# A diffusion step with an expert mixer: moving the scaling of the down results behind the first low pieces, and the context products ahead in their chunks

## Chip, cores and metric

One core of a Trainium2 chip runs the whole program. The metric is the device time in microseconds (us), median of several runs.

## What is computed

One layer over 1024 latent and 256 context tokens, D = 2048: modulation, attention and pooling mixers, and an expert-choice feed-forward, which is where the change lies:

```python
def expert_choice_ffn(x, w_router, w_gate, w_up, w_down):
    cap = EC_CAPACITY_FACTOR * n // N_EXPERTS          # 128 latent rows, 32 context rows
    aff = softmax(x @ w_router, over the tokens)
    g, idx = lax.top_k(aff, cap)                       # for each of 16 experts
    xs = x[idx]
    hcur = silu(xs @ w_gate) * (xs @ w_up)             # D_EXPERT = 1024
    ys = (hcur @ w_down) * g
    return zeros.at[idx].add(ys)
```

All of it is in float32. Latent rows are multiplied in three products of a high and a low part (h_hi w_hi, h_hi w_lo, h_lo w_hi) in a rounded float32 form. In the down product the 32 context rows are multiplied in full float32 instead.

## The kernel before

The stages run one after the other; the last large one, `experts`, takes from about 2210 to 4070 us. It is a loop over 16 experts e (15 in a hardware loop, the last written out), each of NCH = 12 chunks of weights. Chunks c = 0 to 7 are gate and up weights in turn (G0, U0, G1, U1, ... U3 below), NUP = 8 of them; c = 8 to 11 are the ND = 4 down chunks D0 to D3, each 512 output columns wide. Every chunk is 2 MB, loaded by one DMA that SP issues into one of two places of `e_raw` (c % 2).

A chunk is cut into NP = 4 pieces. For each piece ScalarE writes the high part `e_whi` (`make_hi`, L2080) and VectorE the low part `e_wlo` (`make_lo`, L2167). Both do it one chunk ahead: at step c they make the pieces 0 and 1 of chunk c + 1, then some work of chunk c, then pieces 2 and 3 of chunk c + 1, then possibly more work. Each engine's order is written out by hand in its own `expert(e)`; the engines meet only at semaphores. SP may load chunk c when the low pieces of chunk c - 2 are made (for D2: all of D0 and three of D1), since only then `e_raw` has been read.

TensorE: an up chunk is two halves b of 16 k each (L2318). A down chunk d is 8 k of three matmuls with 512 columns (L2336), `e_h` as the weights; k of D0 needs the h block k, whose low half `h_low` (L2206) VectorE writes. The context rows go by `ctx_rows(e, d)` (L2294): 8 k, spread over four groups of 32 rows of a PSUM bank, read straight from `e_raw`. It waits for all eight h blocks, for the weights of D d, and, for d >= 2, for `scale_ys(e, d - 2)`, which frees the bank. The program before calls `ctx_rows` for d = 0 and 1 at the end of D0, for d = 2 at the end of D1, for d = 3 at the end of D2; each call is ctx0 to ctx3 in the text. After D0 and after D1, `turn_xs` (L2281) transposes the rows gathered for the next expert. The main products of D2 and D3 also wait for the same `scale_ys`.

Because the context products read `e_raw`, low piece 2 of D1 waits for ctx0, piece 3 of D1 for ctx1, piece 3 of D2 for ctx2 and piece 3 of D3 for ctx3 (`ctx_multiplied`).

`scale_ys(e, d)` on VectorE takes the latent result of D d (L2215), adds the four groups of the context result (one copied by ScalarE in `copy_first_part`, L2116, three added in L2220) and scales it (L2223). It runs in step c = NUP + d + 1, the last one after the steps. In the steps of D1 and D2 the next expert's rows are modulated (ScalarE) and split (`build_xs`, L2175, and `ctx_lo`, L2181, VectorE) after piece 3. When all four `scale_ys` are done GpSimd adds the rows to `y_resid` by two indirect DMAs and then gathers the rows of the expert after the next.

Of the kernel before, what the change touches and what calls it, by code (L numbers as in the profile page):

```python
# [42 lines left out]
KF = FE // P  # L43
# [1890 lines left out]
def experts(nc, sem, v):  # L1934
# [9 lines left out]
    NUP = 2 * FE // CW  # L1944
# [33 lines left out]
    with ExitStack() as ctx:  # L1978
# [91 lines left out]
        @block.scalar  # L2070
        def _(act):
            def make_hi(e, c, pieces):
                for q in pieces:
                    if q == 0:
                        act.wait_ge(w_loaded[c % 2], e * (NCH * 8) + (c // 2) * 16 + 16)


                    recut = c % NCH in (0, 1, NUP, NUP + 1)
                    act.wait_ge(piece_used, e * EP + c * NP + (NP if recut else q + 1))
                    nc.scalar.activation(piece(whi, c, q), piece(raw, c, q), ACT.Copy).then_inc(w_hi_made, 1)  # L2080

            def modulate_xs(n, groups):

                for r in groups:
                    act.wait_ge(xs_turned, n * NGR + r + 1)
                    act.wait_ge(xs_made, n * XSTEPS)
                    for i in range(KG):
                        k = r * KG + i
                        last = nc.scalar.activation(tmp[:, r, i, :], ps[:, r, i * CAP_L:i * CAP_L + CAP_L], ACT.Identity,
                                                    bias=addT[:, 0, k:k + 1], scale=mulT[:, 0, k:k + 1])  # L2090
                    last.then_inc(xs_modulated, 1)

            def xs_high(n, groups):
                for r in groups:
                    act.wait_ge(xs_modulated, n * NGR + r + 1)
                    nc.scalar.activation(xs[:, r * KG:r * KG + KG, 0:CAP_L], tmp[:, r], ACT.Copy).then_inc(xs_hi, 1)

            def ctx_high(n):

                act.wait_ge(xs_turned, n * NGR + NGR)  # L2100
                nc.scalar.activation(xs[:, :, CAP_L:CAP], ctxT[:, :, ds(n * CAP_C, CAP_C)], ACT.Copy).then_inc(xs_hi, 1)

            def silu(e, j, b):
                act.wait_ge(sum_read, e * (2 * NUP) + 4 * j + b + 1 + AHEAD)
                nc.scalar.activation(gsum[:, b, :], gsum[:, b, :], ACT.Silu).then_inc(silu_made, 1)

            def h_high(e, j, b):
                act.wait_ge(h_made, e * KF + 2 * j + b + 1 + AHEAD)
                nc.scalar.activation(h[:, 2 * j + b, 0:CAP_L], usum[:, b, 0:CAP_L], ACT.Copy).then_inc(h_hi, 1)

            def copy_first_part(e, d):

                act.wait_ge(ctx_multiplied, e * ND + d + 1)
                if d == 0:
                    act.wait_ge(scattered, e * 32 + FIRST)
                nc.scalar.activation(ys_c[:, d * DW:d * DW + DW], ps[0:CAP_C, 5 + (d % 2) * 2, :], ACT.Copy  # L2116
                                     ).then_inc(first_part_copied, 1)

            def expert(e, last=False):
                for c in range(NCH):  # L2120
                    following = c < NCH - 1 or not last
                    if c > NUP:
                        copy_first_part(e, c - NUP - 1)
                    if following:
                        make_hi(e, c + 1, (0, 1))
                    if c < NUP:
                        j = c // 2
                        if c % 2 == 0:
                            if j:
                                h_high(e, j - 1, 1)  # L2130
                            silu(e, j, 0)
                        else:
                            silu(e, j, 1)
                            h_high(e, j, 0)
                    elif c == NUP:
                        h_high(e, KF // 2 - 1, 1)
                    if following:
                        make_hi(e, c + 1, (2, 3))
                    if c in (NUP + 1, NUP + 2) and not last:
                        modulate_xs(e + 1, TURNS[c - NUP - 1])  # L2140
                        xs_high(e + 1, TURNS[c - NUP - 1])
                        if c == NUP + 2:
                            ctx_high(e + 1)
                copy_first_part(e, ND - 1)

            make_hi(0, 0, range(NP))
            for groups in TURNS:
                modulate_xs(0, groups)
                xs_high(0, groups)
            ctx_high(0)  # L2150
            with act.Fori(0, E - 1) as e:
                expert(e)
            expert(E - 1, True)

        @block.vector
        def _(dve):
# [70 lines left out]
            def expert(e, last=False):  # L2227
                for c in range(NCH):
                    following = c < NCH - 1 or not last
                    if c > NUP:  # L2230
                        scale_ys(e, c - NUP - 1, last)
                    if following:
                        make_lo(e, c + 1, (0, 1))
                    if c < NUP:
                        j = c // 2
                        if c % 2 == 0:
                            if j:
                                h_low(e, j - 1, 1)
                            add_halves(e, j, 0, 0)
                        else:  # L2240
                            add_halves(e, j, 1, 0)
                            multiply(e, j, 0)
                    elif c == NUP:
                        h_low(e, KF // 2 - 1, 1)
                        dve.wait_ge(scattered, e * 32 + FIRST)
                        nc.vector.tensor_copy(aff_l[:], gL[:, ds(e, 1)]).then_inc(affinity_or_ctx_sum, 1)
                        nc.vector.tensor_copy(aff_c[:], gC[0:CAP_C, ds(e, 1)]).then_inc(affinity_or_ctx_sum, 1)
                        dve.wait_ge(affinity_or_ctx_sum, e * SUMS + 2)
                    if following:
                        make_lo(e, c + 1, (2, 3))  # L2250
                    if c < NUP:
                        if c % 2 == 0:
                            add_halves(e, j, 0, 1)
                        else:
                            h_low(e, j, 0)
                            add_halves(e, j, 1, 1)
                            multiply(e, j, 1)
                    elif c in (NUP + 1, NUP + 2) and not last:
                        build_xs(e + 1, TURNS[c - NUP - 1])
                        if c == NUP + 2:  # L2260
                            ctx_lo(e + 1)
                scale_ys(e, ND - 1, last)
# [4 lines left out]
            with dve.Fori(0, E - 1) as e:  # L2267
                expert(e)
            expert(E - 1, True)

        @block.tensor
        def _(pe):
# [26 lines left out]
            def expert(e, last_expert=False):  # L2299
                for c in range(NCH):  # L2300
                    s = c % 2
                    done = e * EP + c * NP + SLOTS
                    if c < NUP:
# [4 lines left out]
                        for b in range(2):  # L2308
# [3 lines left out]
                            for k in range(KD):  # L2312
# [4 lines left out]
                                for w, cols in parts if k < KD - 1 else parts[::-1]:  # L2317
                                    last = nc.tensor.matmul(bank[:, 0:cols], w[:, s, at:at + P], xs[:, k, 0:cols],  # L2318
                                                            start=(k == 0 and w is whi),
                                                            stop=(k == KD - 1 and w is whi))  # L2320
                                if k % 8 == 7:
                                    last.then_inc(piece_used, 1)
                    else:
                        d = c - NUP
# [3 lines left out]
                        for k in range(KF):  # L2328
                            if d == 0:
                                pe.wait_ge(h_lo, e * KF + k + 1)  # L2330
                            if k % 2 == 0:
                                pe.wait_ge(w_lo_made, done + k // 2 + 1)
                            wh, wl = (w[:, s, k * DW:k * DW + DW] for w in (whi, wlo))
                            hh, hl = h[:, k, 0:CAP_L], h[:, k, CAP_L:2 * CAP_L]
                            for i, (x, w) in enumerate(((hh, wh), (hh, wl), (hl, wh))):
                                last = nc.tensor.matmul(bl, x, w, start=(k == 0 and i == 0),  # L2336
                                                        stop=(k == KF - 1 and i == 2))
                            if k % 2 == 1:
                                last.then_inc(piece_used, 1)
                            if d == 0 and k == KF - 1:  # L2340
                                ctx_rows(e, 0)
                                ctx_rows(e, 1)
                            if d in (1, 2) and k == KF - 1:
                                ctx_rows(e, d + 1)
                        if d < 2 and not last_expert:
                            turn_xs(e + 1, TURNS[d], (e + 1) * (2 * NUP))
# [163 lines left out]
```

## Time and profile before

| | us |
|---|---|
| median of 3 runs | 4142.86 |
| lowest and highest | 4140.37, 4151.64 |
| the profiled execution's own time | 4140.37 |
| its span, first to last instruction | 4138.7 |

The profile is of one execution. "Idle before" in brackets is the time its engine stood before an instruction, and behind the arrow what it waited for last. Consecutive like instructions are merged with their count. Matmul ends are modelled and overlap the next start, so the distance of starts tells the rate.

### The profile page before, as it was taken

To read this page: it belongs to the slowest core of one execution; us is meant where nothing else is said; L and a number is where in the kernel's file an instruction comes from. 1 tells how busy PE (TensorE), PEld (TensorE's weight loads), DVE (VectorE), ACT (ScalarE), POOL (GpSimd) and SP (SyncE) were. 2 spreads that over 40 slices of the span, in tenths; PEclk is the share of its full clock that TensorE was granted. 3 is DMA by queue.
4 is the path that set the end of the run, shared out by engine and by line. 5 is a ranking of instruction groups with operands and counts; after the bars stand their busy time and mean duration, and the time that the engine had idled before them with its cause. 6 is when DMAs were issued, how large, how long until landed. Compare 5 with 4: busy or idle time off the path is not lost. (4 is left out here: it accounts for less than half of the span.)

```text
span 4138.7 us, 64036 instructions
## 1 busy us (share of the span) xinstructions
PE 3735.7 (90%) x22936; PEld 3308.2 (80%) x22936; DVE 2547.1 (62%) x4765; ACT 1760.6 (43%) x2654; POOL 506.8 (12%) x517
## 2 busy tenths in 40 slices
PE   8999999999899999999977888988989888988981
PEld 4799999999888888888867777777888777777871
DVE  5655555555566664333247777777777777777774
ACT  3611111111577765111045555555455555555453
POOL 0000000000555651101010000000000000000000
PEclk9999999999999999999988999999999999999996
DMA  9434444344665646554165777677777777677767
GB/s 378 139 126 132 138 141 132 119 137 139 188 180 157 188 138 238 185 184 163 56 264 194 240 226 238 220 237 246 238 233 248 242 231 241 218 233 244 246 216 266
DMA packets 556532, 825.31 MB, mean 199 GB/s; under 512 B 24321, under 2 KB 426145, under 8 KB 544673
## 3 DMA queue, kind: packets, MB, share of 16 engines
q1 hardware_dynamic: 532384, 702.27, 51.3%
q0 software_dynamic: 24064, 121.93, 9.5%
q8 instruction: 53, 0.87, 0.1%
q14 instruction: 31, 0.25, 0.0%
HBM read 717.18 MB, written 108.00 MB: 199 GB/s over the span
## 5 line engine op out<-in xcount | busy, mean ns | idle before, releaser
L2318 PE MATMUL ps<-e_xs,e_whi 128*128 128x320 f32 x4096 | 1096.3, 353 | 79.0 <-DVE e_wlo L2167 71.7
L2167 DVE TENSOR_TENSOR e_wlo<-e_raw,e_whi 128x1024 fp32r<-128x1024 f32 x768 | 903.2, 1219 | 415.6 <-ACT e_whi L2080 350.2
L2318 PE MATMUL ps<-e_xs,e_wlo 128*128 128x160 f32 x4096 | 949.7, 242 | 0.0
L2080 ACT ACTIVATE e_whi<-e_raw 128x1024 fp32r<-128x1024 f32 x768 | 760.9, 1046 | 390.1 <-DMA e_raw<-in_w_down 190.5
L2318 PEld LDWEIGHTS ps<-e_xs,e_whi 128*128 128x128 f32 x4096 | 777.0, 194 | 92.8 <-DVE e_wlo L2167 79.3
L2318 PEld LDWEIGHTS ps<-e_xs,e_wlo 128*128 128x128 f32 x4096 | 793.1, 196 | 0.0
L531 PE MATMUL ps<-hhi,p_whi 128*128 128x428 f32 (+1 forms) x1536 | 382.0, 357 | 8.2 <-DVE p_wlo L463 8.2
L481 DVE SCALAR_TENSOR_TENSOR p_acc<-p_modraw,cT,p_acc 128x256 f32<-128x256 f32 x960 | 386.6, 481 | 0.5 <-DMA p_modraw<-in_w_mod 0.5
L2336 PE MATMUL ps<-e_whi,e_h 128*128 128x512 f32 x1024 | 346.7, 406 | 39.4 <-DVE e_h L2206 34.3
L531 PE MATMUL ps<-hlo,p_whi 128*128 128x428 f32 (+1 forms) x1536 | 382.1, 357 | 0.0
L531 PE MATMUL ps<-hhi,p_wlo 128*128 128x428 f32 (+1 forms) x1536 | 380.0, 356 | 0.0
L411 ACT ACTIVATE p_whi<-p_raw 128x1024 fp32r<-128x1024 f32 x64 | 67.9, 1060 | 600.7 <-DMA p_raw<-in_w_in 598.8
L531 PEld LDWEIGHTS ps<-hhi,p_whi 128*128 128x128 f32 x1536 | 286.7, 188 | 17.0 <-DVE p_wlo L463 8.3
L531 PEld LDWEIGHTS ps<-hhi,p_wlo 128*128 128x128 f32 x1536 | 288.5, 188 | 9.8
L531 PEld LDWEIGHTS ps<-hlo,p_whi 128*128 128x128 f32 x1536 | 289.3, 188 | 7.2
L2336 PEld LDWEIGHTS ps<-e_whi,e_h 128*128 128x128 f32 x1024 | 197.3, 193 | 116.6 <-DVE e_h L2206 40.9
L463 DVE TENSOR_TENSOR p_wlo<-p_raw,p_whi 128x1024 fp32r<-128x1024 f32 x64 | 78.4, 1226 | 285.5 <-ACT p_whi L411 285.5
L1509 PE MATMUL ps<-o_whi,mhi 128*128 128x512 f32 x640 | 249.2, 389 | 0.0
L1509 PE MATMUL ps<-o_whi,mlo 128*128 128x512 f32 x640 | 249.1, 389 | 0.0
L1509 PE MATMUL ps<-o_wlo,mhi 128*128 128x512 f32 x640 | 249.0, 389 | 0.0
L2038 POOL TENSOR_TENSOR e_carried<-ident 128x1 f32<-128x1 f32 x31 | 41.3, 1332 | 1511.5 <-DVE e_ys_c L2223 1510.2
L2294 PE MATMUL ps<-e_raw,e_h_ctx 128*32 128x512 f32 x1024 | 146.8, 710 | 86.2 <-DVE e_ys_c L2223 60.1
(250 smaller groups left out, 5205.2 us busy)
## 6 DMA issues: line engine op xcount, KB each, us to landing
e_raw<-in_w_gate SPq DMA_DIRECT2D x64, 2048.0 KB, 8.2
e_raw<-in_w_up SPq DMA_DIRECT2D x64, 2048.0 KB, 8.2
e_raw<-in_w_down SPq DMA_DIRECT2D x64, 2048.0 KB, 8.2
p_modraw<-in_w_mod SPq DMA_DIRECT2D x128, 512.0 KB, 3.5
m_raw<-in_w_mod SPq DMA_DIRECT2D x16, 2048.0 KB, 13.1
p_raw<-in_w_in SPq DMA_DIRECT2D x64, 512.0 KB, 4.7
o_raw<-in_w_out SPq DMA_DIRECT2D x16, 2048.0 KB, 9.1
projT<-p_out_st POOLq DMA_DIRECT2D x30, 640.0 KB, 3.9
```

Source lines behind the costliest of these rows:

```text
L411: nc.scalar.activation(whi[:, q % RING], raw[:, q % RING], ACT.Copy).then_inc(w_hi_made, 1)
L463: nc.vector.tensor_tensor(wlo[:, q % RING], raw[:, q % RING], whi[:, q % RING].bitcast(F32), ALU.subtract).then_inc(w_lo_made, 1)
L481: ins = nc.vector.scalar_tensor_tensor(out=a, in0=w, scalar=cT[:, kk, c:c + 1], in1=a, op0=ALU.mult, op1=ALU.add)
L531: last = nc.tensor.matmul(ps[:, 3 * b + i, 0:tn], w, h[kk][:, t0:t0 + tn], start=(kk == 0 and j == 0), stop=(kk == KD - 1 and j == 2))
L1509: last = nc.tensor.matmul(ps[:, (m * TPG + t) % BANKS, :], x, w, start=(kk == 0 and j == 0), stop=(kk == KD - 1 and j == 2))
L2038: nc.gpsimd.tensor_tensor(carried[:], ident[:, 0:1], ident[:, 0:1], ALU.add)
L2080: nc.scalar.activation(piece(whi, c, q), piece(raw, c, q), ACT.Copy).then_inc(w_hi_made, 1)
L2167: nc.vector.tensor_tensor(piece(wlo, c, q), piece(raw, c, q), piece(whi, c, q).bitcast(F32), ALU.subtract).then_inc(w_lo_made, 1)
L2294: last = nc.tensor.matmul(ps[part * CAP_C:part * CAP_C + CAP_C, bank, :], h_ctx[:, k, :], raw[:, c % 2, k * DW:k * DW + DW], start=(k < NP ...
L2318: last = nc.tensor.matmul(bank[:, 0:cols], w[:, s, at:at + P], xs[:, k, 0:cols], start=(k == 0 and w is whi), stop=(k == KD - 1 and w is whi))
L2336: last = nc.tensor.matmul(bl, x, w, start=(k == 0 and i == 0), stop=(k == KF - 1 and i == 2))
```

## The change

Three orders are changed, no instruction is added or removed. ScalarE's copy of the first context part, and VectorE's `scale_ys`, of chunk c - 1 move in step c behind the pieces 0 and 1 of chunk c + 1, where they were ahead of them. TensorE's `ctx_rows` for d = 0 and 1 move inside D0, behind k = 3, and those for d = 2 and 3 inside D1 and D2, behind k = 5.

```diff
 # ScalarE
             def expert(e, last=False):
                 for c in range(NCH):
                     following = c < NCH - 1 or not last
-                    if c > NUP:
-                        copy_first_part(e, c - NUP - 1)
                     if following:
                         make_hi(e, c + 1, (0, 1))
                     if c < NUP:
...
                     elif c == NUP:
                         h_high(e, KF // 2 - 1, 1)
+                    else:
+                        copy_first_part(e, c - NUP - 1)
                     if following:
                         make_hi(e, c + 1, (2, 3))
 # VectorE
-                    if c > NUP:
-                        scale_ys(e, c - NUP - 1, last)
                     if following:
                         make_lo(e, c + 1, (0, 1))
                     if c < NUP:
...
                         dve.wait_ge(affinity_or_ctx_sum, e * SUMS + 2)
+                    else:
+                        scale_ys(e, c - NUP - 1, last)
                     if following:
                         make_lo(e, c + 1, (2, 3))
 # TensorE, in the k loop of down chunk d
-                            if d == 0 and k == KF - 1:
+                            if d == 0 and k == 3:
                                 ctx_rows(e, 0)
                                 ctx_rows(e, 1)
-                            if d in (1, 2) and k == KF - 1:
+                            if d in (1, 2) and k == 5:
                                 ctx_rows(e, d + 1)
```

## Rows read from the trace of the kernel before

**Rows 1.** The page: span, and a kind of weight load (count, size, us to landing).

```profile
span 4138.7 us, 64036 instructions
...
e_raw<-in_w_gate SPq DMA_DIRECT2D x64, 2048.0 KB, 8.2
```

**Rows 2.** The timeline of SP's DMA queue: start us, length, what is issued.

```profile
2303.86 0.39 SPq L2017 DMA_DIRECT2D e_raw<-in_w_gate  x1
...
2989.92 0.37 SPq L2017 DMA_DIRECT2D e_raw<-in_w_down  x1
...
3004.36 0.37 SPq L2017 DMA_DIRECT2D e_raw<-in_w_gate  x1
...
3015.28 0.37 SPq L2017 DMA_DIRECT2D e_raw<-in_w_up  x1
...
3035.76 0.37 SPq L2017 DMA_DIRECT2D e_raw<-in_w_up  x1
...
3932.64 0.37 SPq L2017 DMA_DIRECT2D e_raw<-in_w_gate  x1
```

**Rows 3.** The timeline of TensorE, D0 to G0 of one expert.

```profile
2977.58 0.40 PE L2336 MATMUL ps<-e_whi,e_h 128*128 128x512 f32 x1
...
2980.08 0.39 PE L2336 MATMUL ps<-e_whi,e_h 128*128 128x512 f32 x1
...
2985.55 0.50 PE L2336 MATMUL ps<-e_whi,e_h 128*128 128x512 f32 x1 [2.47 <-DVE e_h L2206]
...
2986.44 3.64 PE L2294 MATMUL ps<-e_raw,e_h_ctx 128*32 128x512 f32 x32
...
2996.19 0.39 PE L2336 MATMUL ps<-e_whi,e_h 128*128 128x512 f32 x1
...
3010.86 2.98 PE L2294 MATMUL ps<-e_raw,e_h_ctx 128*32 128x512 f32 x16 [4.04 <-DVE e_ys_c L2223]
...
3021.97 0.41 PE L2318 MATMUL ps<-e_xs,e_whi 128*128 128x320 f32 x1 [1.88 <-DVE e_wlo L2167]
```

**Rows 4.** The timeline of VectorE: an earlier expert's piece, then the same expert.

```profile
2406.49 1.23 DVE L2167 TENSOR_TENSOR e_wlo<-e_raw,e_whi 128x1024 fp32r<-128x1024 f32 x1 [5.32 <-PE ps L2294]
...
2988.52 1.23 DVE L2167 TENSOR_TENSOR e_wlo<-e_raw,e_whi 128x1024 fp32r<-128x1024 f32 x1 [2.92 <-PE ps L2294]
...
2991.29 0.75 DVE L2215 SCALAR_TENSOR_TENSOR e_rows_l<-ps,e_aff_l,e_gate_row 128x512 f32<-128x512 f32 x1
...
2994.23 0.74 DVE L2223 SCALAR_TENSOR_TENSOR e_ys_c<-e_ys_c,e_aff_c,e_gate_row 32x512 f32<-32x512 f32 x1
2999.56 4.63 DVE L2167 TENSOR_TENSOR e_wlo<-e_raw,e_whi 128x1024 fp32r<-128x1024 f32 x4 [4.59 <-ACT e_whi L2080]
3005.71 1.30 DVE L2175 TENSOR_TENSOR e_xs<-e_tmp,e_xs 128x512 fp32r<-128x512 f32 x2 [1.52 <-ACT e_xs L2096]
3007.03 0.75 DVE L2215 SCALAR_TENSOR_TENSOR e_rows_l<-ps,e_aff_l,e_gate_row 128x512 f32<-128x512 f32 x1
...
3028.96 2.34 DVE L2167 TENSOR_TENSOR e_wlo<-e_raw,e_whi 128x1024 fp32r<-128x1024 f32 x2
```

**Rows 5.** The timeline of ScalarE, the same expert: arrivals of D2 and U1.

```profile
2998.47 3.90 ACT L2080 ACTIVATE e_whi<-e_raw 128x1024 fp32r<-128x1024 f32 x4 [9.37 <-DMA e_raw<-in_w_down]
...
3048.58 2.00 ACT L2080 ACTIVATE e_whi<-e_raw 128x1024 fp32r<-128x1024 f32 x2 [6.80 <-DMA e_raw<-in_w_up]
```

**Rows 6.** Waits of the expert stage: us in total, times, longest us.

```profile
PE ps L2294 <- DVE e_ys_c L2223: 60.1, 16, 4.0
...
DVE e_xs L2175 <- ACT e_xs L2096: 25.3, 16, 2.5
...
ACT e_whi L2080 <- DMA e_raw<-in_w_down: 190.5, 46, 9.6
```

**Rows 7.** Stretches: busy us of each engine (and count), TensorE clock, DMA share, GB/s.

```profile
2985.00:2991.00 6.00, 5.45 (x44) 2.41 (x45) 2.68 (x7) 1.37 (x2) 0.00 (x0) 1.00 0.00 1
...
3010.00:3014.00 4.00, 3.14 (x17) 0.84 (x18) 4.00 (x4) 4.00 (x11) 0.00 (x0) 0.70 0.43 137
```

## Prediction

> **What bounds the kernel now.** I read the page first, for the span and the usual time of a weight load, 8.2 us [rows 1]. Its busy shares say little here, since the change touches only the expert stage: 16 experts, each eight up chunks (gate and up weights, G0, U0 to G3, U3) and four down chunks (D0 to D3). So next I took the DMA queue's own timeline, for the period of one expert. The load of G0 was issued at 2303.86 us for the second expert and at 3932.64 for the last, 14 periods apart: 116.3 us each [rows 2]. Then I read one expert's down phase on TensorE, VectorE and ScalarE side by side [rows 3 to 5], and at last the waits of the whole stage, to see that the one expert stands for all [rows 6].
>
> What the reader is to see: each period has one long hole, and it is in the down phase. TensorE reaches the last k of D0, needs the low half of the last h block, and waits 2.47 us until 2985.55. It then does k = 7 and both context products ctx0 and ctx1 (32 records from 2986.44, 3.64 us) [rows 3]. VectorE's third low piece of D1 waits for ctx0 and starts at 2988.52 [rows 4]; its end lets SP issue the load of D2 at 2989.92 [rows 2], and ScalarE sees D2 only at 2998.47, after 9.37 us of idling [rows 5]. In that hole VectorE has only one thing to do, and does it: scale_ys of D0, 2991.29 to 2994.97. From 2999.56 on VectorE is the chain: low pieces of D2, the xs build, scale_ys(1), low pieces of D3, scale_ys(2), low pieces of G0, scale_ys(3) and, from 3028.96, low pieces 0 and 1 of U0, with a single idle stretch of 1.52 us between 2999.56 and 3028.96 [rows 4]. The loads of G0 (3004.36), U0 (3015.28) and U1 (3035.76) are issued as those low pieces end [rows 2], and U1, which lands at 3048.58 for ScalarE [rows 5], starts the rest of the period. So the critical loop of an expert is: last h block, ctx0, load of D2, VectorE's queue up to U0, load of U1, up chunks. What counts is where work stands relative to the arrival of D2.
>
> **The change, part by part.**
>
> *ctx0 and ctx1 move from after k = 7 to after k = 3 of D0.* They need all eight h blocks, so now TensorE waits at k = 3. The twelfth matmul of D0 starts at 2980.08 and ends at 2980.47 [rows 3]; the h block still comes at 2985.5. The wait grows from 2.47 to 5.0 us, and k = 4 to 6, until now done ahead of the wait, come after it: 9 matmuls at (2980.08 - 2977.58) / 11 = 0.227 us are 2.0 us. D1 starts later on TensorE by as much; that is hidden, because D1 had ended at 2996.6 and TensorE then stood until D2 landed [rows 3]. The gain: ctx0 no longer stands behind k = 7, which took 2986.44 - 2985.55 = 0.9 us, so the load of D2 could be issued 0.9 us earlier. But the longer wait touches the clock. After a wait of 2.47 us the granted clock was 1.00 (2.4 GHz); after the one of 4.04 us at 3010.86 it was 0.70 on average over 3010 to 3014, part of it at the 1.2 GHz level [rows 7], and that context product took 2.98 us, against 3.64 / 2 = 1.8 us warm [rows 3]. A product that starts directly after 5.0 us of standing should be slow in the same way and lose 1.2 us. The kernel before has this already in some experts: in the second one VectorE waited 5.32 us for ctx0 where the expert at 2988.52 waited 2.92 [rows 4]. I take zero for this part, between -0.9 us (warm) and +0.8 us (cold throughout, where the expert shown was warm).
>
> The Trainium skill, in TensorE: Matmul & The Clock Gate, Part 1: The HAM clock gate, says that half rate is the default and activity releases it; by that the part gains nothing. A sum without it would be the warm one, -0.9 us an expert. The trace agrees, with its 2.98 us.
>
> *scale_ys(0) moves behind the low pieces 0 and 1 of D2 (VectorE), and the copy of its first part behind the high pieces 0 and 1 (ScalarE).* The copy's only reader is scale_ys(0), which moves back further, so it costs nothing. On VectorE the 3.68 us of scale_ys(0) (2991.29 to 2994.23 + 0.74, [rows 4]) leave the hole in which they were free. VectorE now stands at the low piece 0 of D2 from 2991.3 until 2999.56 and runs scale_ys(0) only when D2's first two pieces are done (2 x 1.16 us, from 4.63 / 4): 3001.9 to 3005.6. Price: +3.7 us on the chain. Behind it are queued D2's pieces 2 and 3, whose end issues G0's load, and the whole list above.
>
> *ctx2 moves from after k = 7 to after k = 5 of D1.* It needs scale_ys(0) (it writes the bank that this reads), which was done at 2995 and is now done at 3005.6. TensorE reaches it at about 2998.4 (2985.5, two products partly cold 5.2, k = 4 to 7 of D0 2.7, the eight transposes 0.9, 18 matmuls of D1 4.1) and stands 7 us; ctx2 then starts cold and takes the 3.0 us of the row at 3010.86: until 3008.6. VectorE's piece 3 of D2 waits for ctx2. Piece 2 takes 1.16 of those 3.0 us, so VectorE stands 1.8 us more. Bounds: 1.8 us for ctx2 (warm, +0.7) and 3.6 (twice 1.8, all cold, +2.5).
>
> *scale_ys(1), and ctx3 at k = 5 of D2.* The xs build and D3's pieces 0 and 1 end at 3013.4, scale_ys(1) at 3017.1. TensorE arrives at ctx3 about 3015.4 (3008.6, six matmuls partly cold 1.7, transposes 1.0, 18 matmuls 4.1), waits 1.7 us instead of 4.04, and ends it warm at 3018.9; piece 2 of D3 hides 1.16 of 1.8: +0.65 us on VectorE. Bound: a cold ctx3, 1.2 more. On the other side the idle 1.52 us before the xs build go, since ScalarE has had 5 us more: -1.5 (1.6 by the whole stage, 25.3 us in 16 [rows 6]).
>
> *scale_ys(2) behind pieces 0 and 1 of G0.* VectorE's total up to U0 is the same in either order. It lets TensorE start G0 when D3 ends instead of 1.88 us later [rows 3], but then U0 waits for VectorE. Nothing for the period.
>
> Sum for an expert: 0 + 3.7 + 1.8 + 0.65 - 1.5 = 4.7 us. All of it reaches U0's pieces (3033.7 for 3028.96), and with them the scatter, the load of U1 and the rest, for their distances stay the same. For the last expert there is no next one, but D2, D3 and the three later scale_ys stand in the same chain, without the xs build to take 1.5 back; I count it like the others. 16 x 4.7 = 75 us. On the profiled execution's 4140.4 us (span 4138.7) that makes 4216; the median of the three runs is 2.5 us above that execution, which changes nothing.
>
> **The rivals.**
>
> *D2 is there in time (faster).* If D2's high pieces were ready when VectorE finishes D1, the new order would cost nothing: scale_ys would run beside the context products, and each expert would gain the 0.9 us of ctx0 and the 1.88 us before G0: 16 x 2.8 = 45 us, 4096. It decides where D2 lands 8.3 us earlier, at 2991.3 instead of 2999.56 on VectorE; the change moves the issue by 0.9 at best. ScalarE waited 190.5 us in all for w_down loads [rows 6], so it is the rule, not one expert. Chance 3%.
>
> *A waiting VectorE lets later work by (same).* Then scale_ys(0) would still fall into the hole, and the time would be 4140 less up to 14. Against it: the rows_l part of scale_ys(1) needs only D1's bank, done at 2996.6, and VectorE idled 4.59 us before 2999.56, yet it ran at 3007.03, in its place [rows 3, 4]. Chance 2%.
>
> The Trainium skill (the same page, Architectural detail) calls VectorE's queue strictly first in, first out, which speaks against this change: what was put behind a wait pays for it. The trace agrees, by the row at 3007.03.
>
> *The delay is given back at U1 (same).* U1's load took 12.8 us from 3035.76 to 3048.58, beside the scatter and the gather, where 8.2 is usual [rows 1, 2, 5]. If the shift parted U1 from the scatter, up to 4.6 us would come back, leaving 0.1 an expert: 4142. But the scatter starts at the end of scale_ys(3), whose distance to U1's load does not change. Chance 3%.
>
> *Warm products (slower, less).* With ctx0 and ctx2 at full clock the sum is 4.7 - 0.9 - 1.1 = 2.7 us: 43 us, 4184. Chance 12%.
>
> *Cold products (slower, more).* ctx0 0.8, ctx2 0.6 and ctx3 1.2 worse: 7.3 us, 117 us, 4257. Chance 15%.
>
> **How the numbers follow.** The forecast has 65%, and its time, 4216, is given. The range must leave out no more than 2 in 10: from 4180, just below the warm case, to 4250, most of the way to the fully cold one. A difference under 0.3% (12 us) is about what can't be told from no change. Slower 0.92 (the three cases), same 0.05, faster 0.03.
>
> **What would show it.** In the changed profile: VectorE's idle time before D2's low pieces grows from 4.59 to about 8 us, and scale_ys(0) comes right behind two of them; the context products wait for e_ys_c about 9 us an expert, against 60.1 / 16 = 3.8 now [rows 6]; the wait for e_h is 5 us and stands at the context products; the wait before the xs build is gone; the period between two G0 loads is 121 us instead of 116.3. I would be wrong if scale_ys(0) still ran before D2 lands, if D2's load were issued several us earlier, or if the issue of U1 came later by about 5 us and its landing did not.

## The result

| | us |
|---|---|
| before, median of 3 runs | 4142.86 |
| after, median of 3 runs | 4247.19 (4239.52 to 4252.47) |
| ratio | 1.0245, 95% interval 1.021 to 1.028 |
| profiled execution after | 4233.61, span 4231.7 |

The change costs 104 us; by the interval it is 87 to 116. The medians differ by more than the profiled executions (93 us), since the one profiled is 14 us below its kernel's median; sums made from profiles are held against 93 us below, and 104 where runs are compared.

### The profile page after: what moved, and what is told of

Its sections match the earlier page's. It is cut to its first block and busy times, and to the rows that moved or that the text cites. A ratio compares the mean times of both kernels' runs of the same rounds, so it can differ in the third digit from the quotient of the medians.

```text
span 4231.7 us, 64036 instructions
## 1 busy us (share of the span) xinstructions
PE 3759.9 (89%) x22936; PEld 3319.0 (78%) x22936; DVE 2543.1 (60%) x4765; ACT 1763.0 (42%) x2654; POOL 506.5 (12%) x517
## 5 line engine op out<-in xcount | busy, mean ns | idle before, releaser
L2294 PE MATMUL ps<-e_raw,e_h_ctx 128*32 128x512 f32 x1024 | 177.2, 840 | 209.2 <-DVE e_ys_c L2223 143.3
L531 PEld LDWEIGHTS ps<-hhi,p_whi 128*128 128x128 f32 x1536 | 286.6, 188 | 17.5 <-DVE p_wlo L463 8.6
L2294 PEld LDWEIGHTS ps<-e_raw,e_h_ctx 128*32 128x32 f32 x1024 | 40.7, 140 | 306.9 <-issue 301.7
```

The lines of the kernel that those rows point to most:

```text
L531: last = nc.tensor.matmul(ps[:, 3 * b + i, 0:tn], w, h[kk][:, t0:t0 + tn], start=(kk == 0 and j == 0), stop=(kk == KD - 1 and j == 2))
L2294: last = nc.tensor.matmul(ps[part * CAP_C:part * CAP_C + CAP_C, bank, :], h_ctx[:, k, :], raw[:, c % 2, k * DW:k * DW + DW], start=(k < NP ...
```

## The profile after

First the timeline of SP's DMA queue of the changed kernel, the G0 loads of the second and the last expert.

```profile
2303.07 0.39 SPq L2017 DMA_DIRECT2D e_raw<-in_w_gate  x1
...
4017.03 0.37 SPq L2017 DMA_DIRECT2D e_raw<-in_w_gate  x1
```

(4017.03 - 2303.07) / 14 = 122.4 us an expert, where [rows 2] gave 116.3. That is 6.1 us more, and 16 x 6.1 = 97 us is about the whole loss: the spans differ by 93.

Where in the period? VectorE of one expert, from its wait for ctx0 to U0; the same steps as in [rows 4].

```profile
3015.64 1.23 DVE L2167 TENSOR_TENSOR e_wlo<-e_raw,e_whi 128x1024 fp32r<-128x1024 f32 x1 [3.81 <-PE ps L2294]
...
3026.33 2.36 DVE L2167 TENSOR_TENSOR e_wlo<-e_raw,e_whi 128x1024 fp32r<-128x1024 f32 x2 [7.83 <-ACT e_whi L2080]
3028.61 0.74 DVE L2215 SCALAR_TENSOR_TENSOR e_rows_l<-ps,e_aff_l,e_gate_row 128x512 f32<-128x512 f32 x1
...
3032.22 1.21 DVE L2167 TENSOR_TENSOR e_wlo<-e_raw,e_whi 128x1024 fp32r<-128x1024 f32 x1
3036.03 1.23 DVE L2167 TENSOR_TENSOR e_wlo<-e_raw,e_whi 128x1024 fp32r<-128x1024 f32 x1 [2.61 <-PE ps L2294]
3037.17 1.29 DVE L2175 TENSOR_TENSOR e_xs<-e_tmp,e_xs 128x512 fp32r<-128x512 f32 x2
...
3046.58 1.22 DVE L2167 TENSOR_TENSOR e_wlo<-e_raw,e_whi 128x1024 fp32r<-128x1024 f32 x1 [0.99 <-PE ps L2294]
...
3061.51 2.34 DVE L2167 TENSOR_TENSOR e_wlo<-e_raw,e_whi 128x1024 fp32r<-128x1024 f32 x2
```

In this view the reader is to see four things. The idle time before D2's low pieces grew from 4.59 to 7.83 us: nothing runs in the hole any more. scale_ys(0) now starts at 3028.61, after them, and takes until 3032.22. Piece 3 of D2 waits 2.61 us for ctx2, piece 3 of D3 0.99 us for ctx3. The wait of 1.52 us before the xs build is gone. From D2's first low piece to U0's it is 3061.51 - 3026.33 = 35.18 us, where it was 3028.96 - 2999.56 = 29.40: 5.8 more, and 3.61 + 2.61 + 0.99 - 1.52 = 5.7 of them are these four.

That the one expert stands for the stage is seen in the waits of VectorE's low pieces for context products, all experts together (us in total, times, longest us); first the kernel before, then the changed one.

```profile
DVE e_wlo L2167 <- PE ps L2294: 62.2, 37, 5.3
...
DVE e_wlo L2167 <- PE ps L2294: 127.0, 63, 3.9
```

Sorted by the product that is waited for, in VectorE's timeline of the whole stage, ctx0 and ctx1 together have 65.8 us where they had 59.7, ctx2 41.3 where it had none, and ctx3 19.8 where it had 2.5. Divided by 16 experts that is 0.4, 2.6 and 1.1 us more; with 3.6 for the scaling and 1.6 less for the xs wait it adds up to the 6.1 of the period.

TensorE of the same expert: ctx0 and ctx1, the last matmul of D0, ctx2, ctx3.

```profile
3011.96 5.25 PE L2294 MATMUL ps<-e_raw,e_h_ctx 128*32 128x512 f32 x32 [3.60 <-DVE e_h L2206]
...
3019.78 0.40 PE L2336 MATMUL ps<-e_whi,e_h 128*128 128x512 f32 x1
...
3032.43 3.53 PE L2294 MATMUL ps<-e_raw,e_h_ctx 128*32 128x512 f32 x16 [7.26 <-DVE e_ys_c L2223]
...
3044.59 1.92 PE L2294 MATMUL ps<-e_raw,e_h_ctx 128*32 128x512 f32 x16 [2.07 <-DVE e_ys_c L2223]
```

And the granted clock over the first, second and third of them (column after the five engines' busy times; 1.00 is 2.4 GHz, 0.50 is 1.2).

```profile
3011.00:3015.00 4.00, 3.04 (x16) 0.90 (x20) 0.83 (x5) 1.08 (x2) 0.00 (x0) 0.60 0.00 0
...
3032.00:3036.00 4.00, 3.57 (x17) 0.79 (x17) 1.42 (x2) 4.00 (x8) 0.00 (x0) 0.53 0.00 0
3044.00:3047.00 3.00, 2.40 (x18) 0.98 (x19) 2.00 (x3) 0.00 (x0) 0.00 (x0) 1.00 0.19 58
```

The first pair took 5.25 us where [rows 3] had 3.64; ctx2 took 3.53, nearly all of it at the 1.2 GHz level (0.53 of full speed on average); ctx3, after a wait of only 2.07 us, was at full clock. It was not so in every expert: in seven of the 16 ctx3 took 2.43 to 2.61 us after waits of 2.04 to 2.07, and VectorE then waited 1.49 to 1.67 us for it instead of 0.99. Because of the slow first pair VectorE waited 3.81 us for ctx0 instead of 2.92.

## The experiments

Each kernel was timed beside the kernel before on the same chip, whose medians there were 4142.6, 4140.2 and 4142.0 us. "Period" is the distance of G0 loads as above. Theory A: the later scalings, in VectorE's order, are the loss. Theory B: the context products' earlier place on TensorE is.

### The halves of the change

**Context products early, nothing else** (kernel before plus):

```diff
-                            if d == 0 and k == KF - 1:
+                            if d == 0 and k == 3:
...
-                            if d in (1, 2) and k == KF - 1:
+                            if d in (1, 2) and k == 5:
```

> The kernel before with the context products alone moved ahead (k = 3 of D0, k = 5 of D1 and D2). Theory A: 0.5 us an expert for ctx0 at a lower clock and 0.4 us for ctx3, which waits 5.6 us for scale_ys(1) and then runs cold, so 4143 to 4165, likeliest 4157. Theory B: most of the 104 us, 4210 or more.

Measured 4149.53 us, ratio 1.0013 (1.0002 to 1.0023), period 116.6: about 7 us, not the 104. B falls.

**Scaling late, nothing else** (the changed kernel, with these TensorE lines taken back):

```diff
-                            if d == 0 and k == 3:
+                            if d == 0 and k == KF - 1:
...
-                            if d in (1, 2) and k == 5:
+                            if d in (1, 2) and k == KF - 1:
```

> The kernel before with only scale_ys and the copy moved behind the pieces 0 and 1; the context products stay at the ends of the chunks. Theory A: 3.6 us for scale_ys(0), 2.6 for piece 3 of D2 behind a cold ctx2, 1.0 for ctx3, less 1.5 us of the xs wait, 5.7 us an expert: 4225 to 4245. Theory B: within 15 us of the kernel before.

Measured 4241.10 us, ratio 1.0238 (1.0221 to 1.0255), period 122.4: 98.5 of the 104 us. The loss is in the order of VectorE and ScalarE. ScalarE's copy was never moved apart from the scaling. The rows show no price for it: in the changed kernel the additions that read the copy (L2220) start at 3029.38, as L2215 ends, and low piece 2 of D2 follows the scaling at 3032.22 without a wait for its high piece.

### The three moved scalings, one by one

Each is the kernel before with `scale_ys(i)` and its `copy_first_part(i)` alone behind the pieces 0 and 1. For i = 0:

```diff
-                    if c > NUP:
+                    if c > NUP and c != NUP + 1:
                         scale_ys(e, c - NUP - 1, last)
                     if following:
                         make_lo(e, c + 1, (0, 1))
...
                         dve.wait_ge(affinity_or_ctx_sum, e * SUMS + 2)
+                    elif c == NUP + 1:
+                        scale_ys(e, 0, last)
```

and the same lines with `copy_first_part` in ScalarE's order; for i = 1 and 2 with NUP + 2 and NUP + 3.

> The kernel before with only scale_ys(0) and its copy behind pieces 0 and 1 of D2. Order theory (what counts is whether the scaling stands behind a late arrival): 3.6 us for the scaling, 2.6 for piece 3 of D2 behind a cold ctx2, less 1.5 of the xs wait, 4.7 us an expert, 76 us: 4210 to 4226. Rival (each late scaling costs the same 2 us an expert): about 4175.

Measured 4214.41 us, ratio 1.0184 (1.0167 to 1.0201), period 120.5: 74 us. VectorE, and below it TensorE's ctx2, in this kernel:

```profile
3021.35 2.36 DVE L2169 TENSOR_TENSOR e_wlo<-e_raw,e_whi 128x1024 fp32r<-128x1024 f32 x2 [7.93 <-ACT e_whi L2080]
...
3030.78 1.23 DVE L2169 TENSOR_TENSOR e_wlo<-e_raw,e_whi 128x1024 fp32r<-128x1024 f32 x1 [2.34 <-PE ps L2298]
```

```profile
3027.45 3.26 PE L2298 MATMUL ps<-e_raw,e_h_ctx 128*32 128x512 f32 x16 [8.81 <-DVE e_ys_c L2225]
```

VectorE idles through the hole and ctx2 is slow without any early context product: both terms belong to scale_ys(0) alone.

> The kernel before with only scale_ys(1) and its copy behind pieces 0 and 1 of D3. Order theory: VectorE has D3's high pieces in time, so the scaling itself costs nothing, but TensorE waits 6 us for it at the end of D2 where it waited 4, ctx3 runs cold (3.6 us) and piece 3 of D3 waits 2.6 us for it: 42 us, 4178 to 4190. Rival (it costs as much as scale_ys(0)): about 4219. Rival (nothing, as the sum of VectorE's work is the same): 4143.

Measured 4192.31 us, ratio 1.0129 (1.0112 to 1.0146), period 119.5: 52 us, somewhat over the 38 to 50 expected. VectorE and TensorE in this kernel:

```profile
3033.48 1.23 DVE L2169 TENSOR_TENSOR e_wlo<-e_raw,e_whi 128x1024 fp32r<-128x1024 f32 x1 [2.32 <-PE ps L2298]
```

```profile
3030.18 3.24 PE L2298 MATMUL ps<-e_raw,e_h_ctx 128*32 128x512 f32 x16 [6.56 <-DVE e_ys_c L2225]
```

The scaling itself costs nothing, as D3 is in time; what costs is that TensorE stands 6.56 us for it and ctx3 then runs slowly while VectorE's piece 3 of D3 waits. Over the stage these waits are 40.1 us, where the kernel before had 2.5. What came on top is at the pair before it: VectorE's waits for ctx0 and ctx1 are 70.5 us against 59.7, because the pair took 5.19 to 5.34 us in ten of the twelve experts where all its records are there, and 3.64 in the other two.

> The kernel before with only scale_ys(2) and its copy behind pieces 0 and 1 of G0. Order theory: TensorE begins G0 up to 1.9 us earlier and then waits for U0 by as much; VectorE reaches U0 at the same time; 4137 to 4148. Rival (the earlier start of G0 is worth something): 1.9 us an expert, 4113.

Measured 4141.16 us, ratio 1.0002 (0.9993 to 1.0012), period 116.0. Nothing: nothing behind it waits for a context product, and U0's pieces come no earlier.

Singly the first two cost 74 and 52 us, 126 together, where the run with all the scalings late costs 98.5. With scale_ys(0) late too, TensorE comes to ctx3 late and stands only about 2 us, and ctx3 is mostly at full clock: in that run VectorE's waits for ctx3 are 17.5 us over the stage, against 40.1 with scale_ys(1) alone late. The waits for ctx0 and ctx1 are lower too, 63.8 us against 70.5.

### The changed kernel with scale_ys(0) back

```diff
+                    if c == NUP + 1:
+                        scale_ys(e, 0, last)
                     if following:
                         make_lo(e, c + 1, (0, 1))
...
-                    else:
+                    elif c > NUP + 1:
                         scale_ys(e, c - NUP - 1, last)
```

and the same for the copy.

> The changed kernel with one thing undone: scale_ys(0) and ScalarE's copy for it stand ahead of D2's pieces 0 and 1 again; scale_ys(1), scale_ys(2) and all context products stay where the change put them. Theory A (the loss is VectorE's order: scale_ys(0) sits behind the arrival of D2, and ctx2 behind it): nearly all of the loss goes, 0.5 us an expert stay for a colder ctx0 and 0.7 to 1.0 for ctx3 holding piece 3 of D3, so 4155 to 4165 us. Theory B (the loss is the wait of TensorE inside D0 and D1, that is the early context products): it stays, about 4235.

Measured 4197.93 us, ratio 1.0134 (1.0117 to 1.0151), period 119.4. Neither theory's number: 49 of the 104 us came back, where A had about 87. VectorE and TensorE in this kernel:

```profile
3016.75 4.63 DVE L2169 TENSOR_TENSOR e_wlo<-e_raw,e_whi 128x1024 fp32r<-128x1024 f32 x4 [1.34 <-ACT e_whi L2080]
...
3034.28 1.23 DVE L2169 TENSOR_TENSOR e_wlo<-e_raw,e_whi 128x1024 fp32r<-128x1024 f32 x1 [2.71 <-PE ps L2298]
```

```profile
3030.59 3.64 PE L2298 MATMUL ps<-e_raw,e_h_ctx 128*32 128x512 f32 x16 [5.91 <-DVE e_ys_c L2225]
```

scale_ys(0) is free again, as A has it, though only just: it starts 2.16 us late because the transposes, behind ctx0, ctx1 and four k of D0, now come later, and 1.34 us of the hole are left. But ctx3 took 3.64 us and held piece 3 of D3 for 2.71, where I had counted 0.7 to 1.0. I had taken that number from the sum for the changed kernel, where TensorE is late; with scale_ys(0) back it is early, stands 5.91 us and falls to the lower clock. Over the stage VectorE waits 41.9 us for ctx3, 39 more than in the kernel before, where I had 11 to 16: most of the 33 us by which the time lies above 4165. The run with scale_ys(1) alone late has the like waits for ctx3, 40.1 us, and nearly the same period.

### The clock alone

The changed kernel, with 28 spare matmuls ahead of ctx2's wait, which keep TensorE at work for 6.51 us in the expert shown; their result is never read.

```diff
                 pe.wait_ge(w_loaded[c % 2], e * (NCH * 8) + (c // 2) * 16 + 16)
+                if d == 2:
+                    for _ in range(28):
+                        nc.tensor.matmul(ps[:, 3, :], h[:, 0, 0:CAP_L], h[:, 0:2, :], start=True, stop=True)
                 pe.wait_ge(ys_made, e * (2 * ND) + (2 * (d - 1) if d >= 2 else 0) + AHEAD)
```

> The changed kernel with 28 spare matmuls (about 6.4 us at full clock, into a free bank, never read) ahead of the wait of ctx2, so that TensorE does not stand before it. If the extra 0.8 us of the ctx2 term is the clock alone, ctx2 takes 1.8 to 1.9 us instead of 3.5, VectorE's wait before piece 3 of D2 falls from 2.6 to about 1.0 us, and 1.6 us an expert come back, 26 us: 4215 to 4228. If ctx2 is slow for another reason (its bank, or VectorE beside it), nothing comes back: 4240 to 4255.

Measured 4223.30 us, ratio 1.0196 (1.0179 to 1.0213), 24 us under the changed kernel. TensorE and VectorE in this kernel:

```profile
3034.80 1.92 PE L2297 MATMUL ps<-e_raw,e_h_ctx 128*32 128x512 f32 x16
```

```profile
3036.80 1.23 DVE L2167 TENSOR_TENSOR e_wlo<-e_raw,e_whi 128x1024 fp32r<-128x1024 f32 x1 [0.96 <-PE ps L2297]
```

ctx2 went from 3.53 to 1.92 us and VectorE's wait from 2.61 to 0.96; the granted clock over 3034 to 3037 was 1.00. The bank of ctx2 and VectorE's work beside it are as they were, so its length was the clock. The period is 121.4, 1.0 us less, which gives 16 us; the medians say 24. VectorE's waits for context products bear out the 16: over the stage they are 112.0 us against 127.0. Those for ctx2 fell by 26 us, as expected, but those for ctx0 and ctx1 rose by 7 and those for ctx3 by 4.5, and ctx3 took up to 3.2 us here. So part of the gain was given back at other context products. The medians' further 8 us are not explained; the three runs of the changed kernel alone lie 13 us apart.

### The critical loop tested from the other side

If the loop is last h block, ctx0, load of D2, VectorE's queue, then shortening its first links must pay one for one.

**SP waits for ctx0 itself:**

```diff
-                sp.wait_ge(w_lo_made, e * EP + c * NP + (NP + 3 if c == NUP + 2 else NP))
+                sp.wait_ge(w_lo_made, e * EP + c * NP + NP)
+                if c == NUP + 2:
+                    sp.wait_ge(ctx_multiplied, e * ND + 1)
```

> The kernel before with one edit: SP waits for ctx0 itself before it loads D2. The issue comes at the end of ctx0 instead of one low piece (1.2 us) and its signal later: 1.3 us an expert, 21 us, 4116 to 4126. If VectorE's hole before D2 has other work at its end, nothing: 4140.

Measured 4122.03 us, ratio 0.9957 (0.9943 to 0.9971): 20 us, as expected.

**The last h block's halves ahead of D1's pieces 0 and 1:**

```diff
 # VectorE; ScalarE the same with h_high and make_hi
+                    if c == NUP:
+                        h_low(e, KF // 2 - 1, 1)
                     if following:
                         make_lo(e, c + 1, (0, 1))
...
                     elif c == NUP:
-                        h_low(e, KF // 2 - 1, 1)
                         dve.wait_ge(scattered, e * 32 + FIRST)
```

> The kernel before with one edit: the last h block's halves are made ahead of pieces 0 and 1 of D1. ctx0 starts 1.7 us earlier, and the load of D2 with it: 27 us, 4110 to 4120. TensorE also waits less before k = 7 of D0, so that ctx0 is at full clock in all experts, up to 1 us an expert more in those where it was not: down to 4103.

Measured 4110.47 us, ratio 0.9921 (0.9905 to 0.9938): 32 us. The shorter link is 27 of them by the expectation; the rest fits the clock, since the pair of ctx0 and ctx1 took 3.64 us in all twelve experts where its records are complete, and up to 5.97 in some experts of the kernel before.

**Both edits:**

> The kernel before with two edits on the critical loop as read: SP waits for ctx0 itself before it loads D2, not for the low piece 2 of D1 that waits for ctx0 (1.3 us), and the last h block's high and low halves are made ahead of pieces 0 and 1 of D1 (1.7 us). If the loop is h block, ctx0, load of D2, VectorE's queue, both add up: 3.0 us an expert, 48 us, 4088 to 4105. If the bound is VectorE's or the DMA queue's sum of work, little comes: over 4130.

Measured 4083.36 us, ratio 0.9869 (0.9852 to 0.9886), period 112.5: 57 us under the kernel before, more than expected, and the sum of the two (20 + 32) or a little above. The pair of ctx0 and ctx1 is at 3.64 us here too, which the expectation had left out. VectorE in this kernel, D2's low pieces:

```profile
2968.55 4.63 DVE L2169 TENSOR_TENSOR e_wlo<-e_raw,e_whi 128x1024 fp32r<-128x1024 f32 x4 [3.10 <-ACT e_whi L2082]
```

The hole before D2 is 3.10 us beside the scaling, and VectorE's waits for context products are down to 9.3 us in the whole stage, from 62.2. This is the fastest version of the study.

## Why the prediction was right, and where a term was off

The direction and the mechanism held: a scaling behind the arrival of D2, and a context product behind the scaling. The size held less well. The forecast had 75 of the 104 us, and the measured 4247 us lies only 3 us inside the upper end of the range, so the range held by little.

**What bounds the kernel.** Right. The loop from the last h block over ctx0 and the load of D2 to VectorE's queue is shown from both sides: work put behind D2's arrival cost its full length, and links taken out ahead of it paid.

**scale_ys(0) out of the hole.** Predicted 3.7 us, measured 3.61; alone, with the ctx2 it delays, 74 us, where the measured terms give (3.6 + 2.6 - 1.5) x 16 = 76. VectorE ran nothing while it waited, as before 3007.03 in [rows 4]. The Trainium skill (TensorE: Matmul & The Clock Gate, Architectural detail) has VectorE's queue strictly in order; the trace agrees, with 7.83 us of idling in front of D2's low pieces, while the scaling behind them had its latent result from 3020.2 on (D0's last matmul, at 3019.78).

**ctx2.** The step was right and its size too small. I took 3.0 us from the one cold product of [rows 3], which had stood 4.04 us; this one stood 7.26 us and took 3.53, near the bound of 3.6 that I had put aside. The row that I took was also a short one. ctx3 stood 4.02 to 4.04 us in 14 of the 16 experts of the kernel before and took 2.50 to 3.64 us there, 3.2 in the mean: one expert stood for the stage in its waits, but not in its clock. VectorE's wait was 2.61 us instead of 1.8. The spare matmuls show that this is the clock. The same page of the Trainium skill, in Part 1: The HAM clock gate, says that activity is what lifts the clock from its default half; the run with them agrees, 1.92 us.

**ctx0.** I took zero; it is a small loss. The pair took 5.25 us for 3.64, VectorE waited 3.81 for 2.92, and D2's low pieces started 3026.33 - 3015.64 = 10.69 us after that, for 11.04: 0.5 us in this expert, 0.4 in the mean of the stage. The 0.9 us of k = 7 did come ahead and were lost to the clock. The wait for the h block, which I put at 5.0 us, was 3.60 in this expert and 65.9 / 16 = 4.1 in the mean; the pair was slow all the same.

**ctx3 and the xs wait.** 0.99 us for 0.65, since the signal and the start of the next piece take some tenths that I had left out; the wait of 1.52 us went, as said. That a cold ctx3 would cost 1.2 us more was only a bound: in nine of the 16 experts it stayed warm, in seven it was partly cold and cost about 0.6 more. The mean of the stage is 1.1.

**scale_ys(2).** Nothing, as predicted; the run with it alone late says 1.0002.

**The sum.** 3.6 + 2.6 + 1.0 - 1.5 + 0.5 = 6.2 us where I had 4.7. Over 16 experts that is 24 us more than 75, and on 4140.4 it gives 4240, against 4233.6 for the profiled execution and 4247.2 for the median. The missing part of the forecast is mostly TensorE's clock in the products after a wait. The measured time lies between the forecast's 4216 and what I listed as the rival "cold products", at 4257: nearer to the rival by the median, nearer to the forecast by the profiled execution on which both are built. ctx2 came as cold as the rival has it, ctx0 about half as much, ctx3 in less than half of the experts. The rivals of a gain or no change are out: D2 arrived no earlier, and U1 gave nothing back, as it took 12.3 us from issue to ScalarE's first piece in the mean of 15 experts before and 12.4 after.

## What to carry to other kernels

Before an instruction is moved on an in-order engine, find the latest arrival in its neighbourhood: ahead of it, work is free up to the length of the hole; behind it, each microsecond is paid, and so is what other engines do only after it. Where a short product stands between two waits, price it at the clock that it will have after the wait, and read that from all rounds of the loop, not from one. Two late steps are not additive: one can shift the wait under which the other was slow.

## Not expected of the hardware

The length of a context product does not follow from the wait ahead of it. In the kernel before, ctx3 took 2.50 us in one expert (2894.33) and 3.64 in another (3242.35), both after a wait of 4.0 us. In the changed kernel it took 1.92 us in some experts and 2.43 to 2.61 in others, after 2.04 to 2.07. ctx2 took 3.26 us after 8.81 (scale_ys(0) alone late) and 3.53 after 7.26. The pair of ctx0 and ctx1 took 3.64 us at 2986.44, and 5.34 in the same expert with scale_ys(1) alone late, both times behind a wait of 2.47 us and the k = 7 that follows it. What sets the clock within these bounds is not shown.

And 28 matmuls whose result nobody reads made the kernel faster than the same kernel without them, by 24 us by the medians and 16 by the period.
